# One ring of three PSUM banks for all transposes of a merged attention stage, and an order of its pieces per tile width

## The edit

**Banks.** One tensor `ps_turned` of three banks serves turn_k, turn_p and turn_a. The m-th turn in the common order uses bank m % 3, is told of by `bank_turned[m % 3]`, and waits for `bank_kept[m % 3]` of the turn three before it, whichever kind that is. The copies wait for and count the same two sets. The number of banks in use stays eight.

**Order.** The offsets inside a step and a head come from two tables with one row for each C, where before the same constants held for all.

```diff
+STEP_AT = (
+    (((0.69, 0.89, 1.28, 2.04), 0.7, 2.08, 0.15, 2.49, 0.98, 3.98, 4.74, 1.8),
...
+HEAD_AT = (
+    (2.04, 1.0, 1.26, 4.28, 1.1, 2.79, 0.13, 6.41, 3.57, 0.02, 2.31, 1.94),
...
     for n in range(-1, steps + 1):
         t = 5.0 * n
+        turn, keep, p_turn, p_keep, score, top, exps, values, o_keep = STEP_AT[min(3, max(0, n // 32))][n % 2]
         if n + 1 < steps:
-            for h, dt in enumerate((0.0, 0.2, 2.0, 2.2)):
-                put(t + dt, "turn_k", n + 1, h)
-                put(t + dt + 0.45, "keep_k", n + 1, h)
+            for h in range(H):
+                put(t + turn[h], "turn_k", n + 1, h)
+                put(t + turn[h] + keep, "keep_k", n + 1, h)
             if n + 1 + K_RING < steps:
-                put(t + 2.3, "load_k", n + 1 + K_RING)
+                put(t + turn[H - 1] + 0.01, "load_k", n + 1 + K_RING)
...
-        ps_k = ctx.enter_context(nc.psum_tensor("ps_k", [P, 2, W], F32))
+        ps_r = ctx.enter_context(nc.psum_tensor("ps_turned", [P, BANKS, W], F32))
...
-        ps_t = ctx.enter_context(nc.psum_tensor("p_aT", [P, 4, P], F32))
...
+        turn_at = {what: m for m, what in enumerate(w for w in order if w[0] in ("turn_k", "turn_p", "turn_a"))}
...
+        def wait_bank_free(eng, *what):
+
+            m = turn_at[what]
+            waited(eng, bank_kept[m % BANKS], m // BANKS)
...
                 def turn_k(n, h):
                     if h == 0:
                         pe.wait_ge(k_in[n % K_RING], 16 * PS * (n // K_RING + 1))
-                    if h < 2:
-                        waited(pe, kT_kept[h + 2], n)
-                    elif h == 2:
-                        pe.wait_ge(kT_kept[1], n + 1)
-                    elif n >= 2:
-                        pe.wait_ge(pT_kept, n - 1)
-                    else:
-                        pe.wait_ge(kT_kept[0], n + 1)
+                    wait_bank_free(pe, "turn_k", n, h)
...
                 def turn_p(n):
                     pe.wait_ge(e_done, n + 1)
-                    if n + 2 < ALL:
-                        pe.wait_ge(kT_kept[0], n + 3)
...
+                    wait_bank_free(pe, "turn_p", n)
...
                 def turn_a(g, c):
                     n = chunk_at(g) + c
                     pe.wait_ge(a_done, n + 1)
-                    waited(pe, aT_kept, n)
+                    wait_bank_free(pe, "turn_a", g, c)
```

More of the change, by code:

```diff
@@ L606, in constants @@
     }
+STEP_AT = (
[8 rows of a table added]
+)
+HEAD_AT = (
[4 rows of a table added]
+)
 def attention_order():
-    steps, heads = DB * NPG // PS, NT * H
+    steps, heads = DB * STEPS, NT * H
     at = []
@@ L618, in attention_order @@
         t = 5.0 * n
+        turn, keep, p_turn, p_keep, score, top, exps, values, o_keep = STEP_AT[min(3, max(0, n // 32))][n % 2]
         if n + 1 < steps:
-            for h, dt in enumerate((0.0, 0.2, 2.0, 2.2)):
-                put(t + dt, "turn_k", n + 1, h)
-                put(t + dt + 0.45, "keep_k", n + 1, h)
+            for h in range(H):
+                put(t + turn[h], "turn_k", n + 1, h)
+                put(t + turn[h] + keep, "keep_k", n + 1, h)
             if n + 1 + K_RING < steps:
-                put(t + 2.3, "load_k", n + 1 + K_RING)
+                put(t + turn[H - 1] + 0.01, "load_k", n + 1 + K_RING)
         if 0 <= n < steps:
-            put(t + 3.0, "score", n)
-            put(t + 3.3, "maximum", n)
-            put(t + 3.6, "exps", n)
+            put(t + score, "score", n)
+            put(t + score + top, "maximum", n)
+            put(t + score + exps, "exps", n)
         if n >= 1:
[L630 to L633, removed]
+            put(t + p_turn, "turn_p", n - 1)
+            put(t + p_turn + p_keep, "keep_p", n - 1)
+            put(t + values, "times_v", n - 1)
+            put(t + values + o_keep, "keep_o", n - 1)
             if n % STEPS == 0:
                 for k, what in enumerate(("gap", "weigh", "sum")):
-                    put(t + 4.6 + 0.1 * k, what, n // STEPS - 1)
+                    put(t + values + o_keep + 0.05 * (k + 1), what, n // STEPS - 1)
     for g in range(heads):
@@ L639, in attention_order @@
         C, t = i // 4 + 1, 10.0 * g
+        first, spread, top, exps, gap, rows, mixed, apart, turn, keep, values, o_keep = HEAD_AT[C - 1]
         if h == 0 and i >= 2:
@@ L642, in attention_order @@
         for c in range(C):
-            ts = t - 9.2 + 10.0 * c / C
+            ts = t - 10 + first + 10.0 * c / C * spread
             put(ts, "p_score", g, c)
[L645 to L654, removed]
+            put(ts + top, "p_maximum", g, c)
+            put(ts + top + exps, "p_exps", g, c)
+            tc = t + mixed + apart * c
+            put(tc, "combine", g, c)
+            put(tc + turn, "turn_a", g, c)
+            put(tc + turn + keep, "keep_a", g, c)
+        put(ts + top + gap, "p_gap", g)
+        put(ts + top + max(gap, exps) + 0.05, "p_weigh", g)
+        put(t + min(rows, mixed - 0.01), "p_rows", g)
+        tv = tc + turn + keep + values
+        put(tv, "p_values", g)
+        put(tv + o_keep, "p_keep_o", g)
         if h == H - 1:
-            put(t + 1.7 + 2.0 * C, "store_o", i)
+            put(tv + o_keep + 0.1, "store_o", i)
     return [what for _, _, what in sorted(at)]
@@ L771, in attention, with turned, wait_turned, wait_kept @@
         own = sem("att_dve_own")
[L773 to L783, removed]
+        turn_at = {what: m for m, what in enumerate(w for w in order if w[0] in ("turn_k", "turn_p", "turn_a"))}
+        def turned(*what):
+            m = turn_at[what]
+            return ps_r[:, m % BANKS, :]
+        def wait_turned(eng, *what):
+            m = turn_at[what]
+            eng.wait_ge(bank_turned[m % BANKS], m // BANKS + 1)
+        def wait_bank_free(eng, *what):
+            m = turn_at[what]
+            waited(eng, bank_kept[m % BANKS], m // BANKS)
+        def wait_kept(eng, *what):
+            m = turn_at[what]
+            eng.wait_ge(bank_kept[m % BANKS], m // BANKS + 1)
+        def bank(sems, *what):
+            return sems[turn_at[what] % BANKS]
         def chunks(g):
@@ L931, in turn_a @@
                     pe.wait_ge(a_done, n + 1)
[L932 removed]
+                    wait_bank_free(pe, "turn_a", g, c)
                     for j in range(width(g, c) // P):
[L934 to L935 removed]
+                        last = pe.transpose(turned("turn_a", g, c)[:, j * P:(j + 1) * P], p_probs[:, g % 2, 0, c * CW + j * P:c * CW + (j + 1) * P], ident[:])
+                    last.then_inc(bank(bank_turned, "turn_a", g, c), 1)
                 def p_values(g):
                     n, h, C = chunk_at(g), g % H, chunks(g)
[L939 removed]
+                    for c in range(C):
+                        wait_kept(pe, "turn_a", g, c)
                     waited(pe, po_kept, g)
@@ L982, in keep_k @@
                     waited(act, s_done, n - 1)
[L983 to L986, removed]
+                    wait_turned(act, "turn_k", n, h)
+                    nc.scalar.activation(kTs[:, n % 2, h, :], turned("turn_k", n, h), ACT.Copy)\
+                        .then_inc(bank(bank_kept, "turn_k", n, h), 1)
                 def exps(n):
-                    waited(act, pT_done, n - 1)
+                    if n >= 2:
+                        wait_turned(act, "turn_p", n - 2)
                     act.wait_ge(bias_done, n + 1)
@@ L1006, in p_exps @@
                     if c == 0 and g >= 2:
-                        act.wait_ge(t_done, chunk_at(g - 1))
+                        for last in range(chunks(g - 2)):
+                            wait_turned(act, "turn_a", g - 2, last)
                     for m in range(2):
@@ L1021, in keep_a @@
                         act.wait_ge(c_values, head_of[n - A_RING] + 1)
-                    act.wait_ge(t_done, n + 1)
-                    blocks = width(g, c) // P
-                    nc.scalar.activation(aT[:, n % A_RING, 0:blocks, :], ps_t[:, 0:blocks, :], ACT.Copy).then_inc(aT_kept, 1)
+                    wait_turned(act, "turn_a", g, c)
+                    wd = width(g, c)
+                    nc.scalar.activation(aT[:, n % A_RING, 0:wd // P, :].rearrange("p j t -> p (j t)"),
+                                         turned("turn_a", g, c)[:, 0:wd], ACT.Copy).then_inc(bank(bank_kept, "turn_a", g, c), 1)
                 def p_keep_o(g):
```

41 lines of the change are left out of this document (18 added, 23 removed), and 10 rows, old and new, of tables (HEAD_AT, STEP_AT).

## What the kernel has to compute

```
prompt:  sc = q_m k_m^T * 64^-0.5, causal;  p_m = softmax(sc);  o = (p_0 - lam * p_1) v
sample:  the same, with keys and values = cached pages (gathered by page_table) + the 8 new ones
```

## Baseline

| | us |
|---|---|
| median of three runs | 3808.38 (3805.41 to 3812.8) |
| profiled execution | 3819.49 |
| its span, first to last instruction | 3817.9 |
| attention stage within it | about 824 to 2104 |
| PE busy over the span | 3199.9 (84%) |
| DVE busy over the span | 1396.9 (37%) |
| ACT busy over the span | 1006.9 (26%) |

### Its profile

The page is one execution under the profiler, slowest core; times in us unless marked ns, Lnnn a source line. Parts: engine busy times, 40 slices in busy tenths (PEclk is TensorE's granted clock), DMA queues, the critical chain, the costliest instruction groups (busy, mean ns, idle before and its releaser), DMA issues. The chain is left out here.

```text
span 3817.9 us, 53134 instructions
## 1 busy us (share of the span) xinstructions
PE 3199.9 (84%) x16444; PEld 1717.6 (45%) x16445; DVE 1396.9 (37%) x2713; ACT 1006.9 (26%) x2246; POOL 459.7 (12%) x808
## 2 busy tenths in 40 slices
PE   5799999967777878787878799639999999999970
PEld 1344444445555555455545345324444444444430
DVE  2232322325566565657666345440000000000008
ACT  0122122224444445455545011001111111111104
POOL 0000000013222222112111000000000000000004
PEclk8899999989999999899989899759999999999995
DMA  9310010139787766566655544226458881469629
GB/s 326 128 50 33 36 47 33 41 133 318 256 262 246 244 209 208 179 189 192 196 168 151 183 166 168 101 86 241 159 181 297 326 316 65 159 212 341 249 93 344
DMA packets 281024, 699.73 MB, mean 183 GB/s; under 512 B 29440, under 2 KB 30720, under 8 KB 280696
## 3 DMA queue, kind: packets, MB, share of 16 engines
q1 hardware_dynamic: 207424, 455.13, 35.4%
q0 software_dynamic: 67872, 231.13, 17.4%
q10 hardware_dynamic: 5528, 11.02, 0.8%
HBM read 604.22 MB, written 92.95 MB: 183 GB/s over the span
## 5 line engine op out<-in xcount | busy, mean ns | idle before, releaser
L417 PE MATMUL z<-w_in_sb,hT 128*128 128x512 f32 (+1 forms) x1360 | 602.4, 603 | 0.7 <-ACT hT L452 0.7
L882 PE MATMUL ps_k<-ident,k_ring 128*128 128x128 f32 x2048 | 316.0, 288 | 182.7 <-DVE pT L1086 133.8
L417 PEld LDWEIGHTS z<-w_in_sb,hT 128*128 128x128 f32 (+1 forms) x1360 | 255.4, 190 | 323.6 <-issue 321.1
L799 POOL DMA_DIRECT2D v_ring<-cache_v x512 | 277.9, 543 | 1000.1 <-issue 1000.1
L1811 PE MATMUL e_gu<-wg,xT 128*128 x832 | 368.9, 596 | 12.6 <-DMA wu<-w_exp_up 12.3
L1828 PE MATMUL e_y<-wd,ehT 128*128 x832 | 365.8, 592 | 1.2 <-DVE ehT L1872 1.2
L1811 PE MATMUL e_gu<-wu,xT 128*128 x832 | 365.5, 592 | 0.0
L882 PEld LDWEIGHTS ps_k<-ident,k_ring 128*128 128x128 f32 x2048 | 231.6, 145 | 249.5 <-DVE pT L1086 160.3
L1870 DVE TENSOR_TENSOR hh<-e_gu,sg 128x512 f32<-128x512 f32 x52 | 36.0, 691 | 736.9 <-ACT sg L1850 736.9
L1009 ACT ACTIVATE p_probs<-p_scores,neg_chunk_max 128x512 f32<-128x512 f32 (+3 forms) x320 | 196.4, 619 | 343.6 <-DVE neg_chunk_max L1124 343.6
L986 ACT ACTIVATE kTs<-ps_k 128x512 f32<-128x512 f32 x384 | 222.7, 601 | 94.7 <-PE ps_k L882 94.6
(11 more groups left out here) (298 smaller groups left out, 3493.7 us busy)
## 6 DMA issues: line engine op xcount, KB each, us to landing
v_ring<-cache_v POOLq DMA_DIRECT2D x512, 256.0 KB, 3.9
k_ring<-cache_k SPq DMA_DIRECT2D x512, 256.0 KB, 3.2
wg<-w_exp_gate SPq DMA_DIRECT2D x32, 2048.0 KB, 10.2
wu<-w_exp_up SPq DMA_DIRECT2D x32, 2048.0 KB, 15.1
wd<-w_exp_down SPq DMA_DIRECT2D x32, 2048.0 KB, 13.0
scratch_y<-y SPq DMA_DIRECT2D x52, 512.0 KB, 10.1
scratch_y<-zero_rows POOLq DMA_DIRECT2D x16, 1024.0 KB, 5.2
kT<-w_ada SPq DMA_DIRECT2D x6, 2048.0 KB, 16.5
```

The lines of the kernel that those rows point to most:

```text
L417: last = pe.matmul(z[0:R, c, :], hT[:, k, 0:R], w[:, k, c * 512:(c + 1) * 512], start=(k == 0), stop=(k == KD - 1))
L799: eng.dma_start(ring[:, u, j, :], cache[0, ds(page, 1)].rearrange(layout)).then_inc(arrived[u], 16)
L882: last = pe.transpose(head_bank(n, h)[:, j * P:(j + 1) * P], k_ring[:, n % K_RING, j, h * P:(h + 1) * P], ident[:])
```

## Measured

New time over old: 0.9476, so faster.

The changed kernel takes 3608.89 us (median of 4 runs, 3604.19 to 3616.41) against 3809.22 us for the kernel before beside it: a ratio of 0.9476, 95% interval 0.9457 to 0.9495. It is 200 us faster, where 160 was forecast; 3648 was the forecast time, 3590 to 3745 the range, and 3610 to 3700 the forecast's own range, which 3608.9 misses by 1 us. The profiled execution took 3604.19 us, 215.3 less than that of before.

A forecast was written before the change was run, and what follows sets the result against it. PE bounds the attention stage, waiting for late copies, with memory bounding C = 1. Stretches sum to 1069 against 1248.6 us, 180 less; a tenth kept back leaves 160, so 3648 us on the scale of the runs, range 3590 to 3745.

The forecast's parts named there:

- PE's work per head: Attention stage: PE's pieces from start to start without gaps, 11.2, 13.7, 16.2 and 18.8 us for C = 1 to 4.
- the fifth rival: Attention stage: memory gives more than 326 GB/s and nothing is left over, 3564 us; chance 0.05.
- the 1069 of the sum: The four attention stretches forecast at 1069 us together against 1248.6 before, 180 less.
- the tenth that I kept back: Held back from the 180 us gain for changes of width and queues out of step, leaving 160 less.
- 0.5 of leftover each: Allowance of 0.5 us in each per-head value taken: 13.5 (memory), 14.3 (landings), 16.7 and 19.4 us.
- Memory's floor: C = 1 heads: 4.32 MB at 326 GB/s takes 13.3 us per head, above PE's sum there.
- the batch ends: Where DVE sums 16 steps: at each of seven, 6 us of PE waiting and 2 of slow clock stay.
- The way from K3 over the load: C = 2: K3 frees the page load, issued 3.27 us later, landing 3.8 us after; any late landing lengthens the period.
- Loading as a bound: Rival: C = 1 stays at 14.9 us a head, C = 2 reaches 16; 130 less, 3678 us; chance 0.13.
- DVE in PE's place: Rival: half the removed waits return as waits for DVE; 90 less, 3718 us; chance 0.12.
- The slower rival: Common ring ties key turns to keep_a, late behind ACT's 343.6 us of waits for DVE; 3850 us; chance 0.07.
- the signs I named: Profile signs, among them pT waits under 30 us and DVE key-copy waits at batch ends staying at 35 to 50.

The follow-up runs named there:

- second profile: The changed kernel run once more with no edit and profiled again; 3612.9 us, ratio 0.9476 to the kernel before.
- half pages: Changed kernel loading only half of each key and value page in steps 3 to 63 (C = 1 and 2); 3557.4 us, ratio 0.9333.
- K3 early: Changed kernel with K3 of the C = 2 steps at offset 2.0 instead of 3.6, so its load starts earlier; 3590.4 us, ratio 0.9416.

## Review

### Why the prediction was right

**The mechanism.** PE stood still because copies came late, and a placed order lets them come in time. That held: 160 us of PE's idle time and 52 us of slower clock went, with the same instructions, and in C = 3 and 4 PE is busy for 95%. PE's work per head was the right thing to sum: with the long sums left out, C = 3 took 263.6/16 = 16.5 us a head against a sum of 16.2 and 16.7 taken, C = 4 took 288.4/15.5 = 18.6 against 18.8 and 19.4.

**Bank or order.** The prediction did not divide the gain, and treated the ring as free. Runs did: order 4.4%, ring 0.9% on top of it, or 1.3% by itself. So the ring wasn't free of effect: without it the order gives 33 us less. That keep_p stood behind a reduction was shown by moving it. Which moves of the new order carry the 4.4% was not taken apart further.

**Sizes.** The time came out 39 us below 3648, near the middle between the forecast and the fifth rival (3564: memory gives more than 326 GB/s, and nothing is left over), which was half true. In the profiles the stage came out 32 us below the 1069 of the sum (20 in the second profile), and the tenth that I kept back, 20 us, was not lost either; that is most of the difference between 160 and 215. By stretch C = 1, 3 and 4 came out 19, 5 and 17 us below, C = 2 9 us above. The values that I took don't hold "0.5 of leftover each": it is 0.2 over memory's 13.3, 0.6 for C = 2, 0.5 for C = 3, and 0.6 for C = 4, which is no more than its two placed waits. Three terms were mis-sized:
- Memory's floor, 13.3 us per head at 326 GB/s. That was not even the fullest window of the kernel before: its 20 us from 1044 moved 344 GB/s at a share of 0.97. The kernel after moved more:

```profile
916.00:936.00 20.00, 17.32 (x217) 11.40 (x206) 12.97 (x35) 9.48 (x26) 6.99 (x13) 1.00 1.03 380
```

That would be 11.4 us. C = 1 took 12.3 us a head in this profile and 12.9 in the second, not 13.5: a share of 0.96 in one window of before was not the ceiling. This window also passes the limit of about 358 GB/s from the page "DMA: Bandwidth & Descriptors" of the Trainium skill, section "Where 436 GB/s comes from". That section gets it by dividing a stack's 716 GB/s by two cores; here one core runs, and the measured 380 decides. Loading does hold C = 1 (half pages: 185.4), only at a lower floor.
- The leftover and the batch ends. For the head above (last chunk 256) PE's sum gives 15.9 against 15.35, but over a stretch it was right to 0.3 us (16.5 against 16.2, 18.6 against 18.8). In C = 4 the leftover was not there at all: 19.4 - 18.6 is 12 of its 17 us, and batch ends at 11.2 instead of 16 are the other 5.
- C = 2 was forecast at 245 and took 254. The way from K3 over the load was found, but with a landing of 3.8 us; here it is 4.1, and 25.4 us of waits came. K3 early took them away. The 0.3 us of longer landing explain only some 5 us over 16 heads (an estimate); the waits are 19, the longest 4.0 us, so single loads later than the median make up the rest; why they are late stays open.

**Rivals.** Loading as a bound was half true, in C = 2: 14.9 us a head without its batch ends, between the 14.3 taken and the rival's 16, and 24 us came back with K3 early. DVE in PE's place did not happen: DVE is busy for 80% of the last two stretches, PE for 95%. The slower rival needed the 343.6 us of ACT waiting for maxima to land on key turns; that wait is itself down to 80.9 us. The new tables place p_exps 1.03 to 4.28 units behind its p_maximum, where it was 0.35, so ACT does other pieces in between; and in the ring of three no key turn waits for keep_a. Of the signs I named, one was wrong: the wait for a DVE key copy at batch ends did not stay under that name.

### What to carry to other kernels

Where an engine walks a fixed list, add up its own work from start to start in one full period of the trace; the difference to the period is what an order can win, and here nearly all of it was won where PE was the bound (C = 3 and 4). Placing the lists by hand against durations of the trace shows whether an order has slack at each copy. Judge an order for each shape by itself: the best one for one width made two others as slow as before or slower. Taking away the largest wait alone gave 1.0%, since other waits grew in its place. Compare stretches between profiles only after two profiles of one program have shown how much each scatters.

### What the runs showed of the hardware

A 20 us window moved 380 GB/s with 16 DMA engines on one core, at a share of 1.03 (so shares near 1 are rough). The C = 1 stretch, which moves over 300 GB/s, took 204.7 and 215.0 us in two executions of one program, while the other stretches agreed within 2 us; K3 early, whose code for this stretch is the same, took 219.7. The median landing of a 256 KB key page rose with the load, in the stretches of the changed kernel from 3.5 us at a DMA share of 0.65 over 3.7 at 0.78 and 4.1 at 0.80 to 4.7 at 0.93. The granted clock was 0.98 over the 278 us of C = 3, in which PE's transposes into the ring are busy for 116 of 264 us:

```profile
1294.70:1572.80 278.10, 116.27 (x828) 90.11 (x828) 44.60 (x65) 83.28 (x147) 0.98 0.78 257
```

This row counts only instructions that write or read `ps_turned` (PE, PEld, DVE, ACT).
